# RMS norm handed over by slices of the row instead of by token tile, with its first half-sum taken inside the residual update

### Which function is being tuned?

```python
def _rms(x, g):
    xf = x.astype(jnp.float32)
    y = xf * lax.rsqrt(jnp.mean(xf * xf, axis=-1, keepdims=True) + EPS)
    return y.astype(x.dtype) * g

def _modulate(xn, shift, scale):
    return xn * (1.0 + scale) + shift

def _swiglu(xm, w_in, w_out):
    a, u = jnp.split(xm @ w_in, 2, axis=-1)
    return (jax.nn.silu(a) * u) @ w_out
...
    x = x + 0.5 * ml[:, 2] * _swiglu(_modulate(_rms(x, ffn1_norm[l]), ml[:, 0], ml[:, 1]), ffn1_w_in[l], ffn1_w_out[l])
    h = h + 0.5 * mc[2] * _swiglu(_modulate(_rms(h, ffn1_norm[l]), mc[0], mc[1]), ffn1_w_in[l], ffn1_w_out[l])
    y_c, y_l = _token_mix(...)
    x = x + ml[:, 5] * y_l
    x = x + 0.5 * ml[:, 8] * _swiglu(_modulate(_rms(x, ffn2_norm[l]), ml[:, 6], ml[:, 7]), ffn2_w_in[l], ffn2_w_out[l])
    return _rms(x, final_norm)
...
for l in range(2):   # the second block
    x = x + 0.5 * swiglu(rmsnorm(x, ffn1_norm[l]), ffn1_w_gate[l], ffn1_w_up[l], ffn1_w_down[l])
    h = rmsnorm(x, mix_norm[l])
    proj = h @ w_in[l]
    ...
```

### What does the change do?

Nine norms are turned and handed on in slices of 128 columns for four token tiles at once, or of 256 columns for two; ScalarE works on 256 token columns at a time, and VectorE splits a whole slice. The first product waits for two slices, and later ones for each further slice. The last down chunk runs both hidden tiles of one output tile before the next output tile. VectorE turns the first half-sum into a variance term before its last residual update or updates. The first norm's inputs are loaded ahead of other constants, half of its turning is put ahead of the last two modulation chunks, and the second norm's weight split moves between the two halves of the squares.

```diff
+        def norm_bank(nt, u):
+            return bank[u] if nt == 4 else bank[4 + u]
+        def norm_slices(nt, u):
+            return range(u * 4 // nt, (u + 1) * 4 // nt)
+        NORM = {4: KD, 2: KD // 2}
...
                 for k in range(KD):
+                    if k == KD - 2:
+                        norm(4, range(0, 4))
                     chunk_wait(c.chunk)
...
-            def norm(nt, for_ffn=False):
-                for h in range(2):
-                    for t_ in range(nt):
-                        if h == 0:
-                            pe.wait_ge(rstd_done, c.rstd + t_ + 1)
-                        for j in range(4):
-                            k = 4 * h + j
+            def norm(nt, groups=None):
+                first = groups is None or groups.start == 0
+                for u in groups or range(NORM[nt]):
+                    if u == 6 and groups:
+                        pe.wait_ge(mod_kept, 1)
+                    for k in norm_slices(nt, u):
+                        for t_ in range(nt):
+                            if first and k == 0:
+                                pe.wait_ge(rstd_done, c.rstd + t_ + 1)
...
-                    for q in range(4):
-                        part, half = divmod(q, 2) if f == 0 else divmod(q, 2)[::-1]
+                    steps = [(half, range(KD)) for half in range(2)]
+                    if f == 0:
+                        steps = [(half, norm_slices(nt, u)) for u in range(NORM[nt]) for half in range(2)]
+                    for half, ks in steps:
                         if f == 0 and half == 0:
-                            pe.wait_ge(x_split, c.split - (0 if part else nt))
+                            u = ks.start * nt // 4
+                            pe.wait_ge(x_split, c.split - NORM[nt] + max(u + 1, 2))
...
-                             [(f, t_, n) for n in range(2) for f in fs for t_ in range(nt)]
+                             [(f, t_, n) for n in range(2) for t_ in range(nt) for f in fs]
...
-                norm(2, True)
-                pe.wait_ge(x_split, c.split)
-                if not c.layer:
+                norm(2)
+                c.layer += 1
+                pre_group(range(4), turned=c.split)
+                if c.layer == 1:
                     bias_toeplitz()
...
+            act.dma_start(X[:, 0:2, :], t["x"]).then_inc(inputs, 16)
+            act.dma_start(X[:, 2:4, :], t["ctx"]).then_inc(inputs, 16)
             def modulation():
...
-                act.dma_start(X[:, 0:2, :], t["x"]).then_inc(more_consts, 16)
-                act.dma_start(X[:, 2:4, :], t["ctx"]).then_inc(more_consts, 16)
...
+                    for k in norm_slices(nt, u):
+                        for half in range(nt // 2):
+                            a, b = a_of(2 * half), b_of(2 * half)
+                            cols = slice(half * S, (half + 1) * S)
+                            at = (k - norm_slices(nt, u).start) * nt * P + half * S
+                            ins = act.activation(x_low(nt, k)[:, cols], norm_bank(nt, u)[:, at:at + S], ACT.Identity,
+                                                 bias=0.0 if b is None else b[:, k:k + 1], scale=a[:, k:k + 1])
...
+            def first_vars(nt):
+                dve.wait_ge(squares, c.squares + nt)
+                dve.tensor_scalar(var[:, 0:nt], ss[:, 0, 0:nt], EPS, None, ALU.add).then_inc(var_done, nt)
...
                     for t_ in range(nt):
+                        if (n, t_) == (1, 1):
+                            first_vars(nt)
                         c.full = c.full + 1
                         dve.wait_ge(dn_full, c.full)
                         update(t_, n, down_bank(nt, t_, n), None)
```

More of the change, by code:

```diff
@@ L259, in build @@
         more_consts = sem("more_consts_loaded")
+        inputs = sem("inputs_loaded")
         acc_full = sem("acc_full")
@@ L557, in beside_up @@
                     gate_row(f - 12)
-            def norm(nt, for_ffn=False):
-                for h in range(2):
-                    for t_ in range(nt):
-                        if h == 0:
-                            pe.wait_ge(rstd_done, c.rstd + t_ + 1)
-                        for j in range(4):
-                            k = 4 * h + j
-                            m = pe.matmul(norm_bank(nt, t_, h)[:, j * P:(j + 1) * P], X[:, t_, k * P:(k + 1) * P],
+            def norm(nt, groups=None):
[7 more added lines that the diff above has]
+                                pe.wait_ge(rstd_done, c.rstd + t_ + 1)
+                            at = (k - norm_slices(nt, u).start) * nt * P + t_ * P
+                            m = pe.matmul(norm_bank(nt, u)[:, at:at + P], X[:, t_, k * P:(k + 1) * P],
                                           diag[:, t_, :], start=True, stop=True)
-                            if owed and j == 0:
+                            if owed and t_ == 0:
                                 m.then_inc(owed.pop(), 1)
[L570 to L576, removed]
+                    m.then_inc(x_turned, 1)
+                if first:
+                    c.rstd += nt
+                    c.split += NORM[nt]
             def ffn(nt):
@@ L1008, in pre_bank @@
                 c.pre += 1
-                return bank[(c.pre - 1) % 8]
+                return bank[pre_of(c.pre - 1)]
             def pre_settled(banks):
[L1013 to L1016, removed]
+                for n in range(c.pre - 8, c.pre):
+                    if pre_of(n) in banks:
+                        pe.wait_ge(pre_out[n % 8], n // 8 + 1)
             def pre_group(features, tokens=(), rows=P, cols=None, width=N, x=None, span=S, turned=None, between=None):
@@ L1023, in pre_group @@
                 for part in range(2):
[L1024 to L1027, removed]
+                    halves = [range(CW * part, CW * part + CW)]
+                    if turned is not None and part == 0 and span == S:
+                        halves = [range(0, 2), range(2, 4)]
+                    for ks, (b, at) in [(ks, f) for ks in halves for f in fs]:
+                        if turned is not None and (b, at) == fs[0]:
+                            pe.wait_ge(x_split, turned - (4 if span == S else 8) + (ks.stop // 2 if span == S else ks.stop))
+                        for k in ks:
                             wl, wh = mix_weights(k, slice(at, at + rows), True)
@@ L1270, in layer @@
                     side_pair((yT_high, yT_low))
-                norm(2, True)
+                norm(2)
                 ffn(2)
             modulation()
-            norm(4, True)
+            norm(4, range(4, 8))
             ffn(4)
-            norm(4, True)
+            norm(4)
             mlstm()
             hgrn()
-            norm(2, True)
+            norm(2)
             ffn(2)
@@ L1328, in sqrt_table, with norm @@
                 act.activation(spare[:, :], ident[:, 0:1], ACT.Sqrt)
-            def norm(nt, source, a_of=None, b_of=None, split=0, ahead=None):
+            def norm(nt, source, a_of=None, b_of=None, ahead=None, midway=None):
                 for q in range(2 * nt):
                     n, t_ = divmod(q, nt)
+                    if q == nt and midway:
+                        midway()
                     if source == "residual":
@@ L1353, in norm @@
                     ahead()
-                for q in range(2 * nt):
-                    h, t_ = divmod(q, nt)
+                for u in range(NORM[nt]):
                     c.turned += 1
                     act.wait_ge(x_turned, c.turned)
[L1358 to L1363, removed]
+                    for k in norm_slices(nt, u):
[5 more added lines that the diff above has]
+                                                 bias=0.0 if b is None else b[:, k:k + 1], scale=a[:, k:k + 1])
                     ins.then_inc(x_whole, 1)
@@ L1458, in ffn, with first_modulated @@
                 c.resid += 2 * nt
+            def first_modulated():
+                split(0, 0)
+                act.wait_ge(mod_done, 2)
             def first_ahead():
                 act.dma_start(wg, t["wg"]).then_inc(wg_in, 16)
[L1463 removed]
             def mlstm():
[L1466 removed]
                 act.dma_start(gainB, t["mgain"].to_broadcast([P, D])).then_inc(bias_in, 16)
@@ L1875, in layer @@
                 split(c.block, 1)
-                norm(2, "products", lambda t_: gains2[:, 3 * l + 2, :], lambda t_: None, 2)
+                norm(2, "products", lambda t_: gains2[:, 3 * l + 2, :], lambda t_: None)
                 ffn(2, l == 0)
             modulation()
-            act.wait_ge(more_consts, MORE_CONSTS)
-            norm(4, "inputs", lambda t_: normA[:, t_ // 2, :], lambda t_: modT[:, 0:8, t_ // 2], 4,
-                 lambda: split(0, 0))
+            act.wait_ge(inputs, 32)
+            norm(4, "inputs", lambda t_: normA[:, t_ // 2, :], lambda t_: modT[:, 0:8, t_ // 2],
+                 first_modulated)
             split(0, 1)
             ffn(4)
```

(37 more changed lines are left out.)

43 lines of the change are left out of this document (23 added, 20 removed).

### Where does the old version spend its time?

The page is one execution under the profiler, slowest core; times in us unless marked ns, Lnnn a source line. Parts: engine busy times, 40 slices in busy tenths (PEclk is TensorE's granted clock), DMA queues, the critical chain, the costliest instruction groups (busy, mean ns, idle before and its releaser), DMA issues.

```text
span 2569.5 us, 33028 instructions
## 1 busy us (share of the span) xinstructions
PE 2442.0 (95%) x13542; PEld 2020.1 (79%) x13542; DVE 1425.3 (55%) x2050; ACT 1157.9 (45%) x1634; POOL 15.3 (1%) x47
## 2 busy tenths in 40 slices
PE   6999999899999989998999899999999989998998
PEld 3777778788888777887888887678888878766887
DVE  3222232746656576666666367456666655755665
ACT  4211222525533334444445468444454445864444
POOL 0000000000000000000000000000000000000000
PEclk8999999999999999999999999999999999999999
DMA  7664222313431223554455633345545544334453
GB/s 275 241 242 180 93 87 84 130 66 131 148 130 67 68 97 140 180 195 155 174 191 186 233 142 137 115 149 196 184 173 185 195 178 177 131 115 155 171 191 131
DMA packets 57653, 399.64 MB, mean 156 GB/s; under 512 B 7785, under 2 KB 8305, under 8 KB 10016
## 3 DMA queue, kind: packets, MB, share of 16 engines
q1 hardware_dynamic: 52704, 383.80, 41.0%
q10 hardware_dynamic: 3688, 9.02, 1.0%
q0 software_dynamic: 1120, 4.78, 0.6%
HBM read 396.52 MB, written 2.63 MB: 155 GB/s over the span
## 4 chain that ended last, share of the span: by engine, by line
PE 87%; DVE 6%; ACT 4%; DMA 1%; issue 1%; POOL 0%; ACTq 0%; SPq 0%; DVEq 0%
PE pair L460 81%; DVE ring_parts L1991 1%; DMA ring<-in_stream 1%; PE pair L771 1%; PE pair L566 1%; DVE ring_parts L1983 1%; PE pair L1187 1%; ACT mix_high L1382 1%; PE pair L754 1%; PE pair L1159 1%; PE pair L907 1%; ACT arena L1342 1%; PE pair L1173 1%; ACT arena L1361 0%; DVE xT_parts L1974 0%
## 5 line engine op out<-in xcount | busy, mean ns | idle before, releaser
L460 PE MATMUL pair<-xT_parts,ring_high 128*128 128x512 f32 x2112 | 745.6, 395 | 3.6 <-DVE xT_parts L1974 3.6
L460 PE MATMUL pair<-xT_parts,ring_parts 128*128 128x256 f32 (+2 forms) x2448 | 695.1, 299 | 18.7 <-DVE ring_parts L1991 12.3
L1983 DVE TENSOR_TENSOR ring_parts<-ring,ring_high 128x2048 fp32r<-128x2048 f32 x198 | 453.6, 2292 | 167.4 <-ACT ring_high L1370 167.4
L460 PEld LDWEIGHTS pair<-xT_parts,ring_parts 128*128 128x128 f32 (+1 forms) x2448 | 461.8, 189 | 69.4 <-issue 25.8
L460 PEld LDWEIGHTS pair<-xT_parts,ring_high 128*128 128x128 f32 x2112 | 383.9, 188 | 79.8 <-issue 4.4
L1370 ACT ACTIVATE ring_high<-ring 128x2048 fp32r<-128x2048 f32 x198 | 378.3, 1912 | 93.6 <-DMA ring<-in_stream 93.5
L1414 ACT ACTIVATE arena<-pair 128x512 f32<-128x512 f32 x110 | 66.0, 600 | 311.1 <-PE pair L460 311.1
L1991 DVE TENSOR_TENSOR ring_parts<-ring,mix_high 128x2048 fp32r<-128x2048 f32 x68 | 153.7, 2287 | 76.3 <-ACT mix_high L1382 72.5
L460 PE MATMUL pair<-ring_parts,xT_parts 128*128 128x512 f32 (+1 forms) x448 | 176.5, 394 | 0.9 <-DVE rows L2197 0.9
L460 PE MATMUL pair<-mix_high,xT_parts 128*128 128x512 f32 (+1 forms) x576 | 173.1, 384 | 0.0
L460 PE MATMUL pair<-ring_parts,g_high 128*128 128x512 f32 x440 | 171.4, 390 | 0.0
(11 more groups left out here) (360 smaller groups left out, 3930.3 us busy)
## 6 DMA issues: line engine op xcount, KB each, us to landing
ring<-in_stream SPq DMA_DIRECT2D x338, 1024.0 KB, 4.8
xn<-in_mods SPq DMA_DIRECT2D x14, 1024.0 KB, 6.8
arena<-in_mods SPq DMA_DIRECT2D x14, 1024.0 KB, 8.8
arena<-in_bT ACTq DMA_DIRECT2D x1, 1536.0 KB, 6.8
bias_scratch<-bias_row POOLq DMA_DIRECT2D x1, 1536.0 KB, 8.6
X<-in_x ACTq DMA_DIRECT2D x1, 1024.0 KB
X<-in_ctx ACTq DMA_DIRECT2D x1, 1024.0 KB
arena<-in_bT ACTq DMA_DIRECT2D x1, 1024.0 KB, 8.3
```

The lines of the kernel that those rows point to most:

```text
L460: m = pe.matmul(o, l, r, start=start, stop=stop)
L1983: dve.tensor_tensor(out=ring_r[:, slot].rearrange("p a b -> p (a b)"), in0=w, in1=high[:, slot, :], op=ALU.subtract).then_inc(low_ready, 1)
```

### How long did it take before?

| what | value |
|---|---|
| median of 3 runs | 2564.9 us (2564.3 to 2566.39) |
| the profiled execution, its span | 2571.26 us, 2569.5 us |
| PE busy | 2442.0 us (95%) |
| DVE busy, ACT busy | 1425.3 us (55%), 1157.9 us (45%) |
| chain of waits, by engine | PE 87%, DVE 6%, ACT 4%, DMA 1%, issue 1% |
| one low part of a weight chunk on DVE (L1983) | 2292 ns |
| DMA, mean | 156 GB/s |

### Did it help?

Run time stayed within half a per cent, down by 0.22%.

| | before | changed |
|---|---|---|
| median, 20 runs each on one chip | 2566.18 us | 2562.36 us |
| range | 2564.04 to 2571.93 us | 2555.43 to 2567.34 us |
| ratio of the times, 95% interval | | 0.9978 (0.9972 to 0.9985) |
| profiled execution, its span | 2571.26 us, 2569.5 us | 2562.81 us, 2561.1 us |

The changed kernel is faster by 0.22%, some 4 us. Timed twice more on other chips it gave 0.9964 (0.9951 to 0.9977) and 0.9975 (0.9964 to 0.9986), so the gain is 4 to 9 us where 17 were forecast.

The account below looks back on a forecast made before the run. TensorE, 95% busy, was taken as the bound, so only its pauses at the norms could shrink; 4.4 + 1.2 + 3.6 + 7 + 1, some 17 us, gave 2548 us, with 2538 to 2557 in 8 of 10 cases.

Parts of the forecast that it names:

- two-tile norms ahead of feed-forward blocks, with the earlier half-sums: Five feed-forward norms, waiting some 0.7 us each, give about 1.2 us together; earlier half-sums give perhaps 1 us.
- The later diagonal for two tiles: Two-tile norms: the first slice needs every tile's diagonal, so turning no longer overlaps making the next; estimated 0.6 us lost.
- The mixing norms' 2.2 us each: Two mixing norms: 2.8 us waits behind the turning mostly vanish, less 0.6 us lost; about 2.2 us each, 4.4 in all.
- First norm, 7 us: First norm: sums, diagonals and half the turning go under the modulation chunk loading; about 7 us of 12.2 gained.
- Second norm, 3.6 us: Second norm: tile-by-tile finishing lets VectorE update during the last products; first product near 470.6 instead of 474.17, 3.6 us.
- The rival in the prediction: Modulation delayed 6 us or more, seven norms each lose 1 us, little returned: near 2571 us; slower given 0.04.

### Why was the prediction wrong?

The forecast was 2548 us with a range of 2538 to 2557; the median was 2562.4 us. The direction was right and the size was four times too large. Term by term, by two traces taken near their kernels' medians (spans 2564.7 us before, 2561.1 us after):

| term of the sum | forecast | measured |
|---|---|---|
| start and first norm | 7 faster | 6.3 faster |
| second norm and what follows, to the third norm | 3.6 faster | 2.8 faster |
| two-tile norms ahead of feed-forward blocks, with the earlier half-sums | 2.2 faster | 4.4 slower |
| mixing stage, first NSA layer | 2.2 faster | 6.0 slower |
| mixing stage, second NSA layer | 2.2 faster | 4.9 faster |

**The main cause.** The change put a stop of up to 0.8 us inside each two-tile turning. The sum priced it as idle time, but the turning behind it then ran at the half clock more often, and the five pauses at feed-forward norms became 3.0 to 4.9 us longer in all instead of 2.2 us shorter. From the third norm to the end the changed kernel took 1561.5 us and the kernel before 1556.0, so most of the 9.1 us gained ahead of it was given back. In this part TensorE ran at the half clock, 1.2 instead of 2.4 GHz, for 71.7 us, against 52.6 before; 13 of the 19 us more lie in the turnings themselves. If TensorE is busy in such stretches, each costs half its length, so the extra 19.1 us cost about 9.6; that is an estimate. The busy time bears it out: with the same products and turnings TensorE was busy for 1493.7 us in this part instead of 1485.3, while it stood idle 2.8 us less. A second trace of the changed kernel took 1559.7 us for the part, with 70.0 at the half clock. A third took 1555.2 with 58.1, and so lost nothing there. The other trace of the kernel before took 1556.0 with 58.8. Less half of the half-clock time, the part is 1524.7 to 1526.2 us in the three traces after and 1529.7 and 1526.6 in the two before: a gain of 0.4 to 5 us, where 6.6 were forecast for it. The Trainium skill, page "TensorE: Matmul & The Clock Gate", section "Terms", estimates the penalty in the same way, from the time at the lower clock and the ratio of the clocks. By that rule, the traces agree: the stage that lost most, the first mixing stage, had 27.3 us at the half clock against 17.1, which is 5.1 us of its 6.0, and its busy time rose by 4.5 us.

**What brought the loss.** Two things the change did, shown together by taking both away: with two-tile norms handled by token tile again and the bias copy moved behind the weight splits, the kernel took 2553.9 us where the changed one beside it took 2562.1, and the half clock fell from 70.0 to 50.8 us from the third norm on, in one trace of each. By the mean granted clock of all executions, 0.9818 with both taken away against 0.9799, about 5 of the 8.2 us are the clock (an estimate: 0.0019 more over 2560 us is some 10 us less at the half clock, and these cost half of their length). That kernel lies inside the forecast range: without its two costs the change gives 13.1 us (2567.1 to 2553.9) of the 17 forecast.

- *The later diagonal for two tiles* was a term of the sum: I allowed 0.6 us a norm for the first tile no longer covering the making of the second diagonal. The stop was measured at 0.2 to 0.8 us, so it was seen rightly. What failed is that it was priced as idle time alone. (The sum slipped as well: five waits of 0.7 us less five times 0.6 leave 0.5 us, and 1.2 were put down.) Before, the turning met a half-clock stretch in three of the seven two-tile norms and took 3.94 us in the other four. After, with two passes and then the stop, it met one in four to six of the seven and took 5.8 to 7.6 us there, in three traces. In the four norms where the kernel before turned at full clock, a half-clock stretch came in 16 of 24 turnings over the six traces with the stop (three of the changed kernel, three of variants of it), and in 1 of 12 over the three traces of variants without it. The five pauses at feed-forward norms grew from 45.7 us to between 48.7 and 50.6, where 2.2 us less were forecast with the half-sums, and with only the two-tile order undone they were 44.7.
- *The mixing norms' 2.2 us each* rested on the 2.8 us wait behind the turning. The wait did vanish, and the second layer gained 4.9 us, more than forecast; 2.5 of them are its pause (7.9 instead of 10.4 us). In the first layer I did not follow the bias product that the diff moved on TensorE to its reader on VectorE, which kept its old place ahead of two weight splits. VectorE stood 10.1 us and TensorE 3.2 us. With VectorE's copy moved behind the splits the stop was 0.6 us, but TensorE's wait for the next weight chunk grew from 3.2 to 4.6. The stage took 292.4 us, and in the trace of the changed kernel with as much half clock 294.2: this step cost some 1.8 us. The other two traces, 297.8 and 297.4 us, have 10.2 us more at the half clock.
- *First norm, 7 us:* right. The first product began 4.9 us after the modulation scale where 12.5 had passed; the modulation scale was there at 37.7, 37.4 and 36.7 us in three traces of the changed kernel and at 36.7 in both before, so the inputs and half the turning put inside the modulation delayed it by 1 us at most.
- *Second norm, 3.6 us:* right in mechanism. The last diagonal was written at 454.25 us, 2.8 us after the last product instead of 7.0, and the first product waited for nothing behind the turning. The pause shrank by 4.3 us, from 15.6 to 11.3.
- *The rival in the prediction*, a delayed modulation and 1 us lost at each of seven norms, had the second half nearly right for the five feed-forward norms, which lost 0.6 to 1.0 us each. The pauses of the two mixing norms became shorter by 0.7 to 2.5 us, the modulation came at most 1 us later and not 6, and the gains it thought small were real.

**What stays open.** How the 8.2 us split between the two costs. Each undone alone gave a trace with a shorter first mixing stage (292.0 and 292.4 us), and both undone gave no shorter one (292.3 us). The two-tile order seems the larger by far: with it alone undone, the part from the third norm on took 1550.3 us, and with both 1550.5, but these are traces of each kernel's fastest execution, and the medians (0.9954 and 0.9942 of the kernel before) have intervals that overlap. Why a half-clock stretch comes in one turning with the stop and not in the next stays open too. Nor is the stop the only thing that brings half-clock stretches. With slices kept and the first tile turned whole first, the turnings ran clean in five of seven norms, at 3.84 us, yet 66.3 us at the half clock remained from the third norm on, up to 1.9 us of waiting for the turned X took the stop's place, and the kernel took 2562.2 us against 2557.7 for the changed one beside it. Putting only the start back gave 2563.9 us, which doesn't tell how much of the start's gain reaches the end.

### What carries over to other kernels?

When work is handed over in slices across several producers, the first slice waits for the last producer: keep an order in which one tile's work covers the making of the next tile's operand. When an instruction is moved on one engine, follow its result to the engine that reads it, and see what work queues behind the reader; when a stop is taken away, look whether the next wait grows by as much. And price a new short stop on TensorE not by its idle time alone: look in the trace at what clock the work behind it ran, and compare stages of two traces at equal half-clock time before a difference is put down to an edit.

### What did the runs show of the hardware?

- The same 32 passes took 3.84 to 4.22 us at full clock when unbroken, 4.6 to 4.9 us at full clock with the stop in them, and 5.3 to 7.6 us where a half-clock stretch lay in them. I had not expected a stop of up to 0.8 us behind two passes to bring this on (16 of 24 turnings) where the unbroken turnings of the same four norms, after waits of 1.2 to 2.3 us, nearly all ran at full clock.
- The 20 runs of the changed kernel spread over 12 us (2555.4 to 2567.3), with mean granted clocks of 0.975 in the second slowest and 0.982 to 0.984 in the three fastest.
- A 1 MB weight chunk of the first mixing stage landed in 4.6 to 4.9 us ahead of the bias transfers. Beside the 1.5 MB spread of the bias row over the partitions, or the load of it behind that, chunks took longer: the slowest of the stage took 9.2 to 10.6 us in the eight traces with the bias product behind the first group, and 7.2 to 7.6 us in the three with it ahead (two of the kernel before, one with the product put back). The stage was not faster for that: 296.2 us with the product put back.
